# A routed-expert loop in another order: both gate/up halves together, the sums split around down's first half

**Profiler page.** How to read it: one execution, slowest core, us unless ns; L and a number is a source line. 1 busy time by engine, 2 the same in 40 slices (tenths; PEclk the granted TensorE clock), 3 DMA queues, 4 the chain that set the end, 5 groups by cost and what they waited for, 6 DMA issues and landing times.

```text
span 1254.2 us, 16305 instructions
## 1 busy us (share of the span) xinstructions
PE 1227.6 (98%) x6166; PEld 825.9 (66%) x6166; DVE 662.0 (53%) x970; ACT 427.0 (34%) x619; POOL 60.9 (5%) x68
## 2 busy tenths in 40 slices
PE   9999999999999999999999999999999999999987
PEld 8888888888888888888888886333343334333333
DVE  5497765336365347338434757344454445444447
ACT  5778773223342333333343422211111111111115
POOL 0000000000000000000005200100000000000000
PEclk9999999999999999999999999999999999999999
DMA  7333323362323223222223599999999999999995
GB/s 244 103 93 94 104 63 88 101 174 88 96 68 101 84 67 100 84 84 84 84 67 101 175 401 410 367 412 411 415 415 411 413 415 417 414 417 419 412 422 208
DMA packets 143422, 286.10 MB, mean 228 GB/s; under 512 B 11781, under 2 KB 109173, under 8 KB 118784
## 3 DMA queue, kind: packets, MB, share of 16 engines
q1 hardware_dynamic: 140048, 278.85, 59.7%
q0 software_dynamic: 2544, 4.25, 1.0%
q10 hardware_dynamic: 768, 2.16, 0.4%
HBM read 284.91 MB, written 4.33 MB: 231 GB/s over the span
## 4 chain that ended last, share of the span: by engine, by line
PE 86%; DMA 9%; DVE 3%; ACT 1%; issue 1%; SPq 0%; DVEq 0%; ACTq 0%; POOL 0%; POOLq 0%
PE bank L1568 18%; PE bank L1569 18%; PE bank L1570 18%; PE bank L1905 15%; DMA m_raw<-in_w_e_up_dram 9%; PE bank L1937 7%; PE bank L1961 4%; PE bank L1895 1%; PE bank L1930 1%; DVE wo_lo L918 1%; PE bank L1653 1%; PE bank L1723 1%; PE bank L1597 0%; PE bank L1645 0%; PE bank L1644 0%
## 5 line engine op out<-in xcount | busy, mean ns | idle before, releaser
L1905 PE MATMUL bank<-m_raw,xe 128*64 128x512 f32 x1024 | 233.4, 598 | 12.2 <-DMA m_raw<-in_w_e_up_dram 12.1
L918 DVE TENSOR_TENSOR w_lo<-raw,w_hi 128x1024 fp32r<-128x1024 f32 x120 | 148.1, 1237 | 182.2 <-ACT w_hi L575 180.9
L1568 PE MATMUL bank<-xt_hi,w_hi 128*128 128x512 f32 (+1 forms) x584 | 226.7, 388 | 0.3 <-DVE xt_lo L918 0.3
L1570 PE MATMUL bank<-xt_hi,w_lo 128*128 128x512 f32 (+1 forms) x584 | 225.6, 386 | 0.0
L1569 PE MATMUL bank<-xt_lo,w_hi 128*128 128x512 f32 (+1 forms) x584 | 225.5, 386 | 0.0
L914 DVE TENSOR_TENSOR x<-x,bank 128x1024 f32<-128x1024 f32 x120 | 141.1, 1217 | 100.4 <-PE bank L1961 99.5
L575 ACT ACTIVATE w_hi<-raw 128x1024 fp32r<-128x1024 f32 x120 | 126.1, 1057 | 160.7 <-PE bank L1570 158.3
L1905 PEld LDWEIGHTS bank<-m_raw,xe 128*64 128x64 f32 x1024 | 71.5, 136 | 133.7 <-issue 132.2
L1568 PEld LDWEIGHTS bank<-xt_hi,w_hi 128*128 128x128 f32 x584 | 109.7, 188 | 23.7 <-issue 1.9
L1570 PEld LDWEIGHTS bank<-xt_hi,w_lo 128*128 128x128 f32 x584 | 109.7, 188 | 22.2
L1569 PEld LDWEIGHTS bank<-xt_lo,w_hi 128*128 128x128 f32 x584 | 109.7, 188 | 21.6
(11 more groups left out here) (283 smaller groups left out, 1659.5 us busy)
## 6 DMA issues: line engine op xcount, KB each, us to landing
m_raw<-in_w_e_gate_dram SPq DMA_DIRECT2D x64, 1024.0 KB, 27.0
m_raw<-in_w_e_up_dram SPq DMA_DIRECT2D x64, 1024.0 KB, 27.1
m_raw<-in_w_e_down_dram SPq DMA_DIRECT2D x64, 1024.0 KB, 27.5
raw<-in_w_in_dram SPq DMA_DIRECT2D x88, 512.0 KB, 3.8
raw<-in_w_ret_o_dram SPq DMA_DIRECT2D x16, 512.0 KB, 3.4
raw<-in_w_lru_o_dram SPq DMA_DIRECT2D x16, 384.0 KB, 3.4
raw<-in_w_out_dram SPq DMA_DIRECT2D x8, 512.0 KB, 3.8
x_rows<-in_x_dram SPq DMA_DIRECT2D x4, 512.0 KB, 6.7
```

The source lines that it names most:

```text
L918: return dve.tensor_tensor(dst, a, b_r.bitcast(F32), ALU.subtract)
L1568: pe.matmul(dst, sh, mh, start=first and x == 0, stop=False)
L1570: ins = pe.matmul(dst, sl, mh, start=False, stop=last and x == n - 1)
L1905: last = pe.matmul(bank[side:side + ROWS, 0, :], xe[:, 4 * half + k, :], w[:, FE * k:FE * k + FE], start=half == 0 and k == 0, stop=half = ...
```

**Timings so far.**

| | us |
|---|---|
| three runs, median (lowest to highest) | 1256.27 (1255.84 to 1257.16) |
| the profiled execution, its own time | 1256.03 |
| the span of its profile, first to last instruction | 1254.2 |
| expert loop, from the first gate/up matmul | from 782.8 |
| last down matmul ends | 1236.35 |

**Task.**

```python
def expert_rows(args):
    xb, e = args
    h = jax.nn.silu(xb @ w_e_gate[e]) * (xb @ w_e_up[e])
    return h @ w_e_down[e]

y = jax.ops.segment_sum(y_rows * row_w[:, None].astype(y_rows.dtype), row_tok, num_segments=N + 1)[:N]
...
return _layer_norm(DEEPNORM_ALPHA * x + moe, ln2_g, ln2_b)
```

**Change tried.** Two lists are reordered; no instruction is added or removed and no shape is changed. PE: G2 follows G1 at once, then TX, S01, D1, S23, D2, TH. In the last pass: G1, G2, S01, D1, S23, TH, D2, down of expert 31. DVE: in passes 0 to 29 the gate product comes first, then the adds of tiles 0 and 1; in pass 30 it stays behind the two `rows_low`. ACT, POOL and SP keep their lists.

```diff
             for e in range(LAST):
+                if e < LAST - 1:
+                    gate_up_rows(e + 1)
                 if e:
                     add_z(4 * (e - 1), e == 1, (0, 1))
                 if e == LAST - 1:
...
                     rows_low(0)
                     rows_low(1)
-                gate_up_rows(e + 1)
+                    gate_up_rows(e + 1)
...
                     pe.wait_ge(first_ready, 1)
+                gate_up(e + 1, 1)
+                if e + 2 < EXPERTS:
+                    turn_x(e + 2)
                 if e:
                     combine_next(e - 1, (0, 1))
-                gate_up(e + 1, 1)
+                down(e, ht, 1, (0,))
                 if e:
                     combine_next(e - 1, (2, 3))
-                if e + 2 < EXPERTS:
-                    turn_x(e + 2)
-                down(e, ht, 1, (0,))
                 if e == LAST - 1:
                     turn_h(e + 1)
                 down(e, ht, 1, (1,))
```

**After the run.** Run time stayed within half a per cent, up by 0.28%.

| | before | after |
|---|---|---|
| median of the runs | 1256.07 us (1255.16 to 1257.16, 8 runs) | 1259.07 us (1257.64 to 1262.50, 8 runs) |
| ratio | | 1.0028 [1.002, 1.0037] |
| profiled execution | 1256.03 us, span 1254.2 | 1257.64 us, span 1255.8 |

The changed kernel is 0.28% slower. Its runs fall into two groups, which those of before don't: five from 1257.6 to 1259.3, and three from 1261.97 to 1262.50. The profile caught the fastest of all. So it shows the mechanism, but not by itself why the median lies 1.4 us above it.

The account below looks back on a forecast made before the run. The prediction took the weight stream to bound the kernel, its end set by the last weights' landing and the work behind. 0 for passes 0 to 29 and +3.5 us for the last gave 1259.8 us, range 1257.8 to 1261.8.

Parts of the forecast that it names:

- The loop is the stream's; passes 0 to 29 cost nothing: Expert loop: the weight stream sets the pace, the wait moves from G1 to G2, passes 0 to 29 add 0.
- The growth from 13.97 to 14.2 us a pass in the first stretch: Loop before 1095 us, PE fully busy: a pass grows by this much, still under the stream's 15.22, costing nothing.
- The wait ahead of G2 in pass 28, 2.9 us by the text: Pass 28: PE's gap between G1 and G2 was said to grow to 2.9 us.
- the 0.3 of the text: Passes 1 to 29: the second add was to be ready 0.3 us before S23's tile 3 needs it.
- Rival (b): Each pass pays: tile 3's add late by 1.2 us a pass; +4.3 to +5.5, 1260.6 to 1261.8 us; chance 0.07.
- The last pass costs 3.53: Last pass: S01's chain exposed behind G2, PE waits 2.4 us, TH 3.53 us later; +3.5 in the sum.
- G2 of the last pass within 0.7 us of 1223.98: Sign in the new profile: G2 starts there; a start earlier by 1 us or more would point to (a).
- (a): Rival: earlier released slots quicken the weight stream, end 3.6 us earlier, 1256.2 us, no change; chance 0.10.
- Rows 7 speak against (c): After the last matmul the granted clock stayed 1.00 for over 4 us idle, so (c) was held unlikely.
- (c): Rival: PE's clock falls to 1.2 GHz in the new gaps ahead of G2 and TH; 1265.5 us; chance 0.03.
- The price of (c), +5.7: Last pass: everything from TH to the end of down, 5.7 us, takes twice as long at the lower clock.
- The sum: Whole kernel: 0 for passes 0 to 29, +3.5 for the last; 1259.8 us, 0.28% more; chance 0.79.

Follow-up runs that it names:

- e2_last_as_before: The changed kernel with PE's last pass put back in the old order, passes 0 to 29 in the new one; 1256.30 us, ratio 1.0001.
- f4_s01_back: The changed kernel with S01 alone put back between G1 and G2 in the last pass; 1256.41 us, ratio 0.9998.
- e1_again: The changed kernel run once more, nothing edited; 1259.97 us, ratio 1.0028.
- e4_silu_first: The changed kernel with, in the last pass, ACT's silu ahead of the two x_hi and DVE's gate product ahead of the adds; 1258.45 us, ratio 1.0019.
- g1_after_again: The changed kernel unchanged, run again as partner of g2 on the same chip; 1261.29 us, ratio 1.004.
- f1: The changed kernel with 14 matmuls that nothing reads ahead of TH of the last pass; 1261.36 us, ratio 1.0039.
- g2: The changed kernel with unread matmuls: 9 ahead of TH of the last pass, 3 between G1 and G2 of passes 22 to 29; 1258.94 us, ratio 1.0022.
- e3_only_last: The kernel before with only PE's last pass in the new order; 1261.21 us, ratio 1.0041.
- f3: The kernel before with only PE's last pass in the new order, plus 14 unread matmuls ahead of its TH; 1261.01 us, ratio 1.0033.
- g0_only_last_again: The kernel before with only PE's last pass in the new order, run again; 1260.79 us, ratio 1.0037.
- g3: The kernel before with only PE's last pass in the new order, plus 9 unread matmuls ahead of its TH; 1259.23 us, ratio 1.0022.

**Why the prediction was right, and where it was not.**

- **The loop is the stream's; passes 0 to 29 cost nothing.** Right: e2_last_as_before is at 1.0001, f4_s01_back at 0.9998. The rows show the wait moved from G1 to G2, and 10.46 us for the 10.6 counted. The growth from 13.97 to 14.2 us a pass in the first stretch did not come: from one G1 to the next it is 1025.46 - 1011.58 = 13.88 us before and 1024.89 - 1011.00 = 13.89 after. The wait ahead of G2 in pass 28, 2.9 us by the text, is 1.75, and 2.11 in e1_again. S23's tile 3 came at 1215.15 and its add was done 0.24 earlier (1212.56 + 2.35 = 1214.91), the 0.3 of the text. Rival (b) did not occur.
- **The last pass costs 3.53.** In the traces this is right to the hundredth when counted from G2, 10.11 for 6.58, and the wait is 2.34 for the 2.4 forecast. y_hi_last is 3.50 later against G2. f4_s01_back shows that S01's place is the cause, e4_silu_first that the order of ACT and DVE turns it into a wait. x_lo of tile 3 fitted, as counted: it ends 0.55 ahead of y_lo_last.
- **G2 of the last pass within 0.7 us of 1223.98.** This step failed. It starts at 1222.08, 1.9 us early, the sign that I had named for (a). But (a) is not its explanation: e2_last_as_before has the same passes and starts it at 1224.89, f4_s01_back at 1223.50, g1_after_again at 1223.08. Most of it is scatter: in these kernels G1 of the last pass starts anywhere from 1217.97 to 1220.19, where I had counted 1220.0. One profile can't tell (a) from that; the medians of e2 and f4 can. A part of 0.6 us is the change itself. I took G2 to be held by its load before and after. With S01 between them it starts 4.70 and 4.72 us behind G1 (e2, f4), with S01 behind it 4.11 to 4.17 (the changed kernel, e4, f1, g1, g2). Where G1 itself waits for its load, it is 4.88 before and 4.85 to 4.88 with the last pass changed alone (e3, f3, g0, g3).
- **"Rows 7 speak against (c)."** This step failed, and it is the one to learn from. The earlier trace rows show 1.00 for four microseconds behind the last matmul. I took this to mean that a wait of 2.4 us is safe. In g1_after_again the clock is still at 1.00 through the wait of 2.35 us, and falls about 1 us after PE has begun again. The fall comes late, so a row that shows 1.00 during an idle time doesn't say that the idle time is free. The Trainium skill, "TensorE: Matmul & The Clock Gate", section "HAM oscillation — how this bites in real kernels", describes a wait for a DMA behind which the next group of matmuls starts cold. e1_again shows the fall behind such a wait, g1 behind a wait for DVE, with 3.05 us for D2 in place of 1.94. In both the group starts at 1.00 and the clock falls about 1 us later, and on that point the measurement decides.
- **The price of (c), +5.7.** Also wrong. I let everything from TH to the end of down run at half speed. In g1's rows the clock is back at 1.00 by 1238, before down of 31 ends, and each fall costs PE 1.70 us (e1_again in pass 28, e3_only_last and g1_after_again at TH).
- **The sum.** 1259.8 was forecast and 1259.07 measured, but the +3.0 is made of other parts than my +3.5, and that the two lie so close is in part luck. The chain is 3.53 from G2, but the 0.6 that G2 gains counts against it: from G1 to TH it is 14.22 us after and 11.28 in e2_last_as_before, which has the same passes ahead, so 2.94 more. The same count for e4_silu_first gives 12.20 - 11.28 = 0.92 and, with 1.33 in the final rows, 2.25, where 2.2 was measured. With the falls filled away, g2 is 2.4 us above the kernel before, for these 2.9. g3 is 2.7 above, though its passes are the old ones and G2 gains nothing there, so 3.5 would be due. The intervals of both, 1.6 to 4.0, hold these figures; whether the rest is more than scatter is open. On top comes the lost clock, nothing in some runs and at least one fall in others. That is where the runs near 1262 come from, as far as g2 and the mean clocks show. What decides whether a wait of this length is followed by a fall in a given execution is open too.

No version that ran is faster than the kernel before by more than its interval. f4_s01_back equals it, and shows no harm from the new order as long as S01 stays under the landing of G2's weights in the last pass.

**What to carry to other kernels.**

Work that fills a wait for a load may start a chain on other engines; when it is moved, follow the lists of those engines in order, above all in the last pass, where no later pass takes the delay up. Price each new wait of PE twice: for its length, and for the clock behind it, and read the clock in the stretch after PE has resumed. Where a wait can't be removed, matmuls that nothing reads can keep the clock, as in g2 and g3, but size them by the time of a group of known count, and under the wait.

**What the runs showed of the hardware.**

- The granted clock fell to 0.50 after PE had been idle for 2.11 us (e1_again) and 2.34 to 2.35 us (e3_only_last, g1_after_again). It didn't after 2.35 us in g0_only_last_again, 2.34 in the profile of the changed kernel, 2.32 ahead of TH in e1_again, and 2.18 ahead of a G2 in e2_last_as_before.
- The fall lay behind the wait. In g1_after_again PE resumed at 1233.19, the clock was 1.00 until 1234, 0.50 from 1234.5 to 1237.5, and 1.00 again from 1238. Such a fall cost PE 1.70 us in each of the three profiles that have one.
- One matmul of ident by ident (128x128 f32) leaves two records and takes 0.24 us at the full clock (3.39 us for 14).
